# Inverting the 32x32 diagonal blocks of the delta rule: elimination on VectorE exchanged for block doubling on TensorE

## The diff under test

`take_inner` copies the blocks unnegated and with the column of the block running fastest. The inverse of each 32x32 block is then built by doubling: level 0 (pairs) is `I` minus the masked block on VectorE, and levels 1 to 4 each compute `X - X (M_lev X)`, where `M_lev` is the block under the mask of that level. For each level and each of two groups of 16 systems TensorE makes 64 matmuls of 32x32 for `Y = M_lev X` and 64 for `Z = X Y` (`small`), ScalarE copies `Y` out of PSUM, VectorE subtracts `Z` and transposes the result. GpSimd masks the blocks of levels 2 to 4. The masks are five new constants of 32 columns. The rest of the stage is as before.

```diff
--- before.py
+++ after.py
@@ -93,6 +93,9 @@
     out["dft_nsin64"] = twice((-np.sin(ang) / 8).astype(np.float32))
     out["upto"] = (a[:, None] <= a[None, :]).astype(np.float32)
     out["later_pos"] = np.where(a[None, :] <= a[:, None], 0.0, -NEG).astype(np.float32)
+    for lev in range(5):
+        m = level_mask(lev, True)
+        out[f"inner{lev}"] = np.concatenate([m[32 * r:32 * r + 32, 32 * r:32 * r + 32] for r in range(4)], axis=0)
     out["eye32"] = np.tile(np.eye(32, dtype=np.float32), (4, 1))
     out["sooner_neg"] = np.where(a[:, None] <= a[None, :], 0.0, NEG).astype(np.float32)
     for d, later_free in enumerate((True, False)):
@@ -1915,10 +1918,8 @@
         def blocks(ap, n):
             return ap.rearrange("p (e n) -> p e n", n=n)
 
-        lanes = ring[:, spare[0], 0:1024]
-        rank1 = ring[:, spare[0], 1024:2048]
+        ml = ring[:, spare[0], :].rearrange("p (l n) -> p l n", l=4)
         inner, xt32, x32, y32 = (ring[:, spare[1], 1024 * i:1024 * i + 1024] for i in range(4))
-        inner_turned = inner.rearrange("p (i e) -> p e i", e=NE)
         pair64 = cv[:, 4:8, :].rearrange("p a n -> p (a n)")
         u_v = ring[:, spare[0], 0:2048].rearrange("p (h c n) -> p h c n", h=GH, c=TT)
         w_t = ring[:, spare[0], 2048:4096].rearrange("p (a n) -> p a n", a=4)
@@ -2093,7 +2094,7 @@
                     act.wait_ge(mt_set, h + 1)
                     for r in range(4):
                         q = slice(32 * r, 32 * r + 32)
-                        last = act.mul(inner_turned[q, TT * h:TT * h + TT, :], c4(mt[:, h, :])[q, :, q], -1.0)
+                        last = act.copy(blocks(inner, 32)[q, TT * h:TT * h + TT, :], c4(mt[:, h, :])[q, :, q])
                     last.then_inc(inner_set, 1)
 
                 exps(0)
@@ -2113,13 +2114,17 @@
 
         NG2 = 2
         W = 512
-        x_set2, t_set = sem("x_set2"), sem("t_set")
+        m_set, i_set, y_done, y_out, z_done, x_set2, t_set = (
+            sem(n) for n in ("m_set", "i_set", "y_done", "y_out", "z_done", "x_set2", "t_set"))
         sub_done, sub_out, cross_done, corner_set, side_set, full_set, zero_set = (
             sem(n) for n in ("sub_done", "sub_out", "cross_done", "corner_set", "side_set", "full_set", "zero_set"))
         y6_done, y6_a, y6_v, z6_done = sem("y6_done"), sem("y6_a"), sem("y6_v"), sem("z6_done")
 
         def part(ap, g):
             return ap[:, g * W:(g + 1) * W]
+
+        def mask32(lev, n):
+            return C(f"inner{lev}").rearrange("p (o n) -> p o n", o=1).to_broadcast([P, n, 32])
 
         x64 = blocks(pair64, 64)
         xt_all = XT.rearrange("p h (c n) -> p (h c) n", c=TT)
@@ -2130,10 +2135,14 @@
             @block.gpsimd
             def _(pool):
                 pool.memset(x64[0:64, :, :], 0.0).then_inc(zero_set, 1)
+                for lev in range(2, 5):
+                    for g in range(NG2):
+                        pool.tensor_tensor(blocks(part(ml[:, lev - 1, :], g), 32), blocks(part(inner, g), 32),
+                                           mask32(lev, 16), ALU.mult).then_inc(m_set, 1)
                 pool.wait_ge(zero_set, 1)
                 for g in range(NG2):
                     es = slice(16 * g, 16 * g + 16)
-                    pool.wait_ge(t_set, g + 1)
+                    pool.wait_ge(t_set, 2 * 4 + g + 1)
                     for r in range(2):
                         q = slice(32 * r, 32 * r + 32)
                         last = pool.tensor_copy(x64[q, es, q], x_b[q, es, :])
@@ -2142,22 +2151,20 @@
             @block.vector
             def _(dve):
                 link = chain(dve, "inner_chain")
-                row = lanes.rearrange("p (i j) -> p i j", j=32)
+                eye = C("eye32").rearrange("p (o n) -> p o n", o=1).to_broadcast([P, 16, 32])
                 for g in range(NG2):
-                    link(dve.transpose(part(lanes, g), part(inner, g)))
-                for j in range(1, 31):
-                    n = 31 - j
-                    step = rank1[:, 0:n * j].rearrange("p (i k) -> p i k", k=j)
-                    link(dve.tensor_tensor(step, row[:, j + 1:32, j:j + 1].to_broadcast([P, n, j]),
-                                           row[:, j:j + 1, 0:j].to_broadcast([P, n, j]), ALU.mult))
-                    link(dve.tensor_tensor(row[:, j + 1:32, 0:j], row[:, j + 1:32, 0:j], step, ALU.add))
-                link(dve.memset(lanes[:, 0:1024:33], 1.0))
-                turned = xt32.rearrange("p (e i) -> p i e", i=32)
-                for g in range(NG2):
-                    dve.transpose(turned[:, 16 * g:16 * g + 16, :], row[:, 16 * g:16 * g + 16, :]).then_inc(x_set2, 1)
-                dve.wait_ge(x_set2, NG2)
-                for g in range(NG2):
+                    link(dve.tensor_tensor(blocks(part(xt32, g), 32), blocks(part(inner, g), 32), mask32(0, 16), ALU.mult))
+                    link(dve.tensor_tensor(blocks(part(xt32, g), 32), eye, blocks(part(xt32, g), 32), ALU.subtract))
                     dve.transpose(part(x32, g), part(xt32, g)).then_inc(t_set, 1)
+                    dve.tensor_tensor(blocks(part(ml[:, 0, :], g), 32), blocks(part(inner, g), 32), mask32(1, 16),
+                                      ALU.mult).then_inc(i_set, 1)
+                for lev in range(1, 5):
+                    for g in range(NG2):
+                        n = 2 * (lev - 1) + g + 1
+                        dve.wait_ge(z_done, n)
+                        dve.tensor_tensor(part(x32, g), part(x32, g), bank(2 * g + 1), ALU.subtract).then_inc(x_set2, 1)
+                        dve.wait_ge(x_set2, n)
+                        dve.transpose(part(xt32, g), part(x32, g)).then_inc(t_set, 1)
                 for g in range(NG2):
                     es = slice(16 * g, 16 * g + 16)
                     dve.wait_ge(cross_done, g + 1)
@@ -2177,6 +2184,10 @@
 
             @block.scalar
             def _(act):
+                for lev in range(1, 5):
+                    for g in range(NG2):
+                        act.wait_ge(y_done, 2 * (lev - 1) + g + 1)
+                        act.copy(part(y32, g), bank(2 * g)).then_inc(y_out, 1)
                 for g in range(NG2):
                     act.wait_ge(sub_done, g + 1)
                     for a in (1, 3):
@@ -2208,8 +2219,28 @@
 
             @block.tensor
             def _(pe):
+                def small(b, g, lhs, rhs):
+
+                    for e in range(16 * g, 16 * g + 16):
+                        for r in range(4):
+                            q = slice(32 * r, 32 * r + 32)
+                            at = b * 512 + 32 * (e % 16)
+                            last = pe.matmul(psum[q, at:at + 32], lhs[q, e, :], rhs[q, e, :], start=True, stop=True)
+                    return last
+
+                for lev in range(1, 5):
+                    for g in range(NG2):
+                        if lev == 1:
+                            pe.wait_ge(i_set, g + 1)
+                        else:
+                            pe.wait_ge(m_set, 2 * (lev - 2) + g + 1)
+                        pe.wait_ge(t_set, 2 * (lev - 1) + g + 1)
+                        small(2 * g, g, blocks(ml[:, lev - 1, :], 32), x_b).then_inc(y_done, 1)
+                    for g in range(NG2):
+                        pe.wait_ge(y_out, 2 * (lev - 1) + g + 1)
+                        small(2 * g + 1, g, xt_b, y_b).then_inc(z_done, 1)
                 for g in range(NG2):
-                    pe.wait_ge(t_set, g + 1)
+                    pe.wait_ge(t_set, 8 + g + 1)
                     for e in range(16 * g, 16 * g + 16):
                         for a in (0, 2):
                             src, dst = slice(32 * a, 32 * a + 32), slice(32 * a + 32, 32 * a + 64)
```

## The program it belongs to

```python
def gated_delta_rule_chunked(q, k, v, g, beta):
    '''S_t = exp(g_t) S_{t-1} (I - beta_t k_t k_t^T) + beta_t v_t k_t^T,  o_t = S_t q_t / sqrt(dk).
    q, k: (B, T, H, DK) unit-norm; v: (B, T, H, DV); g (log decay <= 0), beta: (B, T, H).
    Chunked form: within-chunk UT transform via unit lower-triangular solve, scan over chunks.'''
    f32 = jnp.float32
    b_sz, t_len, n_h, dk = q.shape
    dv = v.shape[-1]
    c = GDN_CHUNK
    n_chunks = t_len // c

    def chunks(a):
        a = a.astype(f32).reshape((b_sz, n_chunks, c, n_h) + a.shape[3:])
        return jnp.moveaxis(a, (1, 3), (0, 2))

    qc = chunks(q) * (dk ** -0.5)
    kc = chunks(k)
    vc = chunks(v)
    bc = chunks(beta)
    gc = jnp.cumsum(chunks(g), axis=-1)
    incl = jnp.tril(jnp.ones((c, c), bool))
    strict = jnp.tril(jnp.ones((c, c), bool), -1)
    decay = jnp.exp(jnp.where(incl, gc[..., :, None] - gc[..., None, :], -jnp.inf))
    kb = kc * bc[..., None]
    m_low = jnp.where(strict, jnp.einsum('nbhik,nbhjk->nbhij', kb, kc) * decay, 0.0)
    a_mat = m_low + jnp.eye(c, dtype=f32)
    u = lax.linalg.triangular_solve(a_mat, vc * bc[..., None], left_side=True, lower=True, unit_diagonal=True)
    w = lax.linalg.triangular_solve(a_mat, kb * jnp.exp(gc)[..., None], left_side=True, lower=True, unit_diagonal=True)
    attn = jnp.einsum('nbhik,nbhjk->nbhij', qc, kc) * decay

    def step(state, inp):
        q_c, k_c, u_c, w_c, attn_c, g_c = inp
        v_new = u_c - jnp.einsum('bhck,bhkv->bhcv', w_c, state)
        o_c = (jnp.einsum('bhck,bhkv->bhcv', q_c * jnp.exp(g_c)[..., None], state)
               + jnp.einsum('bhij,bhjv->bhiv', attn_c, v_new))
        g_last = g_c[..., -1:]
        state = (state * jnp.exp(g_last)[..., None]
                 + jnp.einsum('bhck,bhcv->bhkv', k_c * jnp.exp(g_last - g_c)[..., None], v_new))
        return state, o_c

    s0 = jnp.zeros((b_sz, n_h, dk, dv), f32)
    _, o = lax.scan(step, s0, (qc, kc, u, w, attn, gc))
    return jnp.moveaxis(o, (0, 2), (1, 3)).reshape(b_sz, t_len, n_h, dv)
```

## Baseline

| what | value |
|---|---|
| time, median of 3 | 2563.9 us (2560.68 to 2566.12) |
| profiled execution: its own time / its span | 2563.9 / 2561.0 us |
| busy in the span: PE, PEld, DVE, ACT, POOL | 91%, 69%, 39%, 29%, 6% |
| TensorE instructions in the records (matmuls / weight loads) | 13050 / 13050 |
| bytes on the queue `q8 instruction`, whole span | 1.69 MB in 103 packets |
| 1186 to 1190 us: granted TensorE clock, PE busy | 1.00, 2.23 of 4 us |
| 1190 to 1194 us | 1.00, 0 of 4 us |
| 1194 to 1198 us | 0.51, 0 of 4 us |
| 1198 to 1225 us: clock, PE busy, DVE busy | 0.50, 0 of 27 us, 23.97 of 27 us |
| 1225 to 1230 us: clock, PE busy | 0.50, 4.88 of 5 us |
| 1300 to 1305 us / 1330 to 1340 us: clock | 0.50 / 1.00 |

### Its profile

How to read it: one execution, slowest core, us unless ns; L and a number is a source line. 1 busy time by engine, 2 the same in 40 slices (tenths; PEclk the granted TensorE clock), 3 DMA queues, 4 the chain that set the end, 5 groups by cost and what they waited for, 6 DMA issues and landing times. The chain is left out here.

```text
span 2561.0 us, 30975 instructions
## 1 busy us (share of the span) xinstructions
PE 2343.2 (91%) x13050; PEld 1772.9 (69%) x13050; DVE 1009.0 (39%) x1724; ACT 738.6 (29%) x1239; POOL 152.3 (6%) x189
## 2 busy tenths in 40 slices
PE   6978999888999999994889999999987997999997
PEld 3535655667888877884767888887855556788885
DVE  2013356334333326746234433423336663442333
ACT  2123311223222223314223322412103552341331
POOL 0003200000000000002000000000022440000000
PEclk8989999889999998987569999999996999999999
DMA  7020013411232122100021222212110004122210
GB/s 296 37 86 33 1 67 124 174 66 66 83 115 99 74 75 98 67 34 1 2 99 66 99 99 99 99 69 95 72 33 1 2 2 164 66 99 99 99 66 33
DMA packets 17114, 195.88 MB, mean 76 GB/s; under 512 B 2000, under 2 KB 3152, under 8 KB 5072
## 3 DMA queue, kind: packets, MB, share of 16 engines
q1 hardware_dynamic: 15824, 189.67, 19.7%
q10 hardware_dynamic: 1152, 4.23, 0.4%
HBM read 189.70 MB, written 2.10 MB: 75 GB/s over the span
## 5 line engine op out<-in xcount | busy, mean ns | idle before, releaser
L1636 DVE TENSOR_TENSOR wsp_mlp<-ring,wsp_mlp 128x1024 fp32r<-128x1024 f32 x128 | 156.8, 1225 | 437.5 <-ACT wsp_mlp L1598 437.5
L1598 ACT CAST wsp_mlp<-ring 128x1024 fp32r<-128x1024 f32 x128 | 134.3, 1049 | 348.7 <-PE psum L1583 344.3
L1580 PE MATMUL psum<-hs_mlp,wsp_mlp 128*128 128x512 f32 x512 | 201.4, 393 | 8.1 <-DVE hs_mlp L1469 8.1
L1580 PE MATMUL psum<-acts_mlp,wsp_mlp 128*128 128x512 f32 x512 | 202.4, 395 | 0.0
L1582 PE MATMUL psum<-hs_mlp,wsp_mlp 128*128 128x512 f32 x512 | 201.1, 393 | 0.0
L1583 PE MATMUL psum<-hs_mlp,wsp_mlp 128*128 128x512 f32 x512 | 200.9, 392 | 0.0
L1582 PE MATMUL psum<-acts_mlp,wsp_mlp 128*128 128x512 f32 x512 | 199.2, 389 | 0.0
L1583 PE MATMUL psum<-acts_mlp,wsp_mlp 128*128 128x512 f32 x512 | 199.2, 389 | 0.0
L1636 DVE TENSOR_TENSOR wsp_ffn<-ring,wsp_ffn 128x1024 fp32r<-128x1024 f32 x66 | 80.9, 1225 | 236.5 <-ACT wsp_ffn L1598 236.5
L423 PE MATMUL psum<-hsev,wspev 128*128 128x512 f32 x672 | 158.2, 398 | 3.9 <-DVE wspev L403 3.9
L423 PEld LDWEIGHTS psum<-hsev,wspev 128*128 128x128 f32 x672 | 129.6, 193 | 32.1 <-DVE wspev L403 4.7
(11 more groups left out here) (419 smaller groups left out, 3940.0 us busy)
## 6 DMA issues: line engine op xcount, KB each, us to landing
ring<-weights SPq DMA_DIRECT2D x85, 2048.0 KB, 8.2
ring<-weights SPq DMA_DIRECT2D x3, 1024.0 KB, 5.2
xT<-xin SPq DMA_DIRECT2D x2, 1024.0 KB, 7.1
cst<-consts ACTq DMA_DIRECT2D x1, 1841.0 KB, 13.9
ring<-weights SPq DMA_DIRECT2D x1, 1280.0 KB, 5.9
mixT<-ctxin ACTq DMA_DIRECT2D x1, 1024.0 KB, 15.4
ring<-weights SPq DMA_DIRECT2D x2, 512.0 KB, 3.5
arena<-arena_low SPq DMA_DIRECT2D x8, 128.0 KB, 2.4
```

The costliest lines, as they stand in the source:

```text
L1580: pe.matmul(tile_bank(g, j), w_hi, src[:, 0, k0 + i, :], start=(first and i == 0), stop=False)
L1598: act.copy(wsp[:, q % 2, 0, :], raw_view(q)).then_inc(s["w_hi"], 1)
L1636: dve.tensor_tensor(wsp[:, q % 2, 1, :], raw_view(q), wsp[:, q % 2, 0, :].bitcast(F32), ALU.subtract).then_inc(s["w_lo"], 1)
```

## Forecast, written ahead of the run

VectorE's elimination was taken to bound the stretch, with 26.4 us on the path while TensorE idles. The terms +32 - 4 + 1 were put near +28, so 2592 us, range 2566 to 2602.

## Timing with the edit

The kernel now needs 1.1% more time.

| | before | after |
|---|---|---|
| time, median | 2562.3 us (2556.3 to 2566.1, 4 runs) | 2590.0 us (2582.0 to 2596.2, 4 runs) |
| ratio to before, 95% interval | | 1.0108, 1.0073 to 1.0145 |
| profiled execution: its own time / its span | 2563.9 / 2561.0 us | 2596.7 / 2594.9 us |
| TensorE matmul records | 13050 | 15098 |
| queue `q8 instruction` | 103 packets, 1.69 MB | 120 packets, 1.97 MB |

The kernel became slower by 27.7 us in the median; between the two profiled executions the span grew by 33.9 us. All of this lies between ScalarE's copies ahead of the changed stage and the end of the joins behind it: the first matmul behind the joins (the products with `kbg`) starts at 1281.74 us where it started at 1247.86, 33.9 us later, and that distance stays the same up to the last VectorE line, within the rounding (2586.8 against 2553.0 us).

What follows compares the result with a forecast made beforehand.

Steps and rivals of the forecast that it cites:

- +32 for the stage: Stretch of the old VectorE elimination: 16 batches at 3.7 us, 59 us in place of 26.4.
- -4 for ScalarE: ScalarE's block copies: 32 pieces at 419 ns fall to an estimated 270 with runs; of 4.8 us, 4 counted.
- +1 behind it: Batches following the changed stretch: they lose about 1 us more to the supply of instructions.
- the supply of TensorE's instructions: New small matmuls: one 16 KB packet, about 64 float32 matmuls, every 3.7 us; 16 batches take 59 us.
- The step from one gap and three packets to a rate: Kernel before: packets 3.6 and 3.9 us apart and 1.17 us of "issue" in line 2226, read as 3.7 us a packet.
- The bound by arithmetic: New small matmuls: about 1.7 us a batch, 6.9 us a level, 31 us for the stretch with 2.8 us ahead.
- the start and the head start: Changed stretch: 2.8 us more for masks and transposes on VectorE at the start, 3 us less for instructions loaded ahead.
- The way to a faster kernel: Changed stretch: supply keeps up, clock returns to full, about 5 us a level, some 23 in all; near 2556 us, chance 0.07.

## Looking back

### Why the prediction was right, and where some of its terms were short

The forecast was a slower kernel by 28 us, 2592 us; measured were 2590.0 us against 2562.3, a ratio of 1.0108 (1.0073 to 1.0145). The direction and the cause were right. That 27.7 us lies so near to 28 is partly luck: the forecast's terms (+32 for the stage, -4 for ScalarE, +1 behind it) add up to +29, and in the profiled execution the same three came to +33.9.

**The main cause is the supply of TensorE's instructions.** The elimination that the change took away had held TensorE for 26.35 us. In its place came 1024 matmuls of 32x32, and TensorE gets these at 64 in about 3.7 us: bursts of 1.93 us, then gaps of 1.5 to 2.0 us that end with "issue" and with no other engine, one packet of 16 KB on the instruction queue to each burst, each gap some nine records inside a batch, behind its wait for the other engines. With the 1024 matmuls put alone beside the old elimination, with nothing to wait for, the stream took 57.3 us and the kernel 2592.6 us. With half of the matmuls left out the gaps went and the kernel took 2563.9 us, 0.2% above the kernel before, which took 2560.4 us beside it. With twice the columns in each matmul, at a clock that went up to its full level there, the bursts were 1.94 us, the gaps stayed and the kernel took 2590.2 us.

**The step from one gap and three packets to a rate held.** The prediction had read the rate off the kernel before: three packets 3.6 and 3.9 us apart, 16 KB each, and one idle stretch of 1.17 us in the midst of a line with nothing to wait for. It took 3.7 us for 64 matmuls from this; 3.70 was measured over 14 bursts, and the 1024 matmuls put alone brought 16 packets more, 64 to a packet. The Trainium skill, "Runtime: NRT & Kernel Launch", section "Instruction fetch mechanics", says that the instructions come in blocks of 16 KiB, 256 of them, fetched while the block before is executed, and that a crossing is mostly hidden. The packets here have that size, and 64 matmuls with four instructions each (two records of a matmul, two of a weight load) make 256; but the crossing isn't hidden in this stage, it costs 1.5 to 2.0 us each time, and the measurement decides.

**The bound by arithmetic was rightly set aside.** 1.7 us a batch was the estimate from two blocks of the array at work; with four the burst took 1.93 us with its tail, so the blocks do work side by side. Sixteen such bursts would have been 31 us in place of the 61.5 that the stage took.

**Another reading of the same rate falls by the trace.** 64 matmuls are 128 records, and 3.7 us for 128 is 29 ns each. The Trainium skill, "TensorE: Matmul & The Clock Gate", section "Wait — 56ns, not 53.3ns?", states that one matmul never starts less than about 25 ns after another; by it a batch would be an estimated 3.2 us of steady issue. Here 128 records fit into one burst of 1.93 us, about 15 ns each, and the rest is a gap; so the trace does not agree, the measurement decides, and no steady floor for one matmul makes the time here.

**The term for the stage was some 2.5 us short, and the step that failed is the start and the head start.** Counted were 59 us for the stage: 2.8 to begin, 59 for sixteen batches, and 3 less for what is loaded ahead. In the profiled execution it was 61.5 us: 3.75 to begin, and from the first small matmul to the join 57.8 us, only 1.4 below sixteen times 3.7. In the preparation that masks the blocks for the first level, VectorE's operations with two inputs took 0.83 to 1.58 us beside GpSimd's products, all but the first, against 0.65 to 0.69 alone; so it took 8.2 us, and TensorE stood 2.58 us ahead of its second batch. With GpSimd's products held back until it was done, the preparation took 5.4 us, the first matmul came after 2.8 us as counted, and the stage took 58.4 us, 2.0 of the 3.1 us less being gained before the third full burst. That run shows the cause, and not the order of the rows: the first of the stretched operations begins 1.0 us before GpSimd's first product in the record. In the stream of 1024 matmuls alone the head start was worth 1.9 us, 57.3 against 59.2. The Trainium skill, "SBUF — State Buffer", section "Who interferes with whom", says that a VectorE instruction with two inputs in SBUF contends with a GpSimd instruction that reads SBUF; the trace agrees, since the transposes with their one input stayed at 0.71 us in the same stretch while the operations with two were stretched.

**ScalarE's part came as counted.** The prediction had 4 us for ScalarE's copies of the blocks ahead of the stage, for being written in runs in place of scattered; they took 294 ns each against 419. From the first of these copies to VectorE's start of the stage it was 16.56 us after (1178.17 to 1194.73) and 20.57 before (1178.20 to 1198.77), so 4.0 us were gained, as forecast. That the layout did it is not shown by a run, for the change also made a plain copy of a multiplication by -1; in the kernel before, though, such a multiplication of 32x512 elements out of PSUM took 586 ns and a copy within SBUF 613.

**The joins behind the stage lost more than counted:** from their first matmul to the next stage 25.5 us against 22.7, so 2.8 us where the prediction counted 1. Their own small matmuls now come out of the same starved stream: TensorE stood 3.2 us in "issue" there, 1.81 of them right at the start, where it was 1.2 before. The profiled sum is +35.2 for the stage, +2.8 behind it and -4.0 ahead of it, 33.9 us before rounding. The median of the runs moved by 27.7 us; the spread of single runs, 2582.0 to 2596.2 us, is wider than the 6 us between these two figures, and the profiled execution, at 2596.7 us, lies just above it.

**The way to a faster kernel did not open.** It had needed a supply that keeps up and a clock that returns to full. The granted clock stayed at 0.50 through the changed stage. In the run with twice the columns it did go to 1.00, and the batches still came every 3.57 us with 1.3 to 2.0 us of idle time in each, so the clock alone would hardly have brought the time back.

### What to carry to other kernels

Before a chain on VectorE is exchanged for many tiny matmuls, count TensorE's instructions as well as their columns: here 64 float32 matmuls of 32x32 held 1.93 us of work and cost 3.7 us, so a stream is paid by its instructions when its work for one packet is shorter than the packet's own time. One idle stretch marked "issue" in the midst of a line, with packets on the instruction queue at even distances around it, was enough here to read that price from the kernel before. And masks that are not needed yet are better put on GpSimd behind VectorE's two-input operations than beside them: that took the preparation from 8.2 to 5.4 us, though no gain in the whole kernel's time was shown.

### What the runs showed of the hardware that was not expected

- Granted clock: with 32 columns in each small matmul it stayed at 0.50, its lower level of 1.2 GHz, all through the changed stage (0.50 from 1203 to 1250 us), though TensorE was busy for half of that time. With half of the matmuls left out, two blocks of the array at work and no gaps, it was busy for 21.61 of 22 us (1203 to 1225 us) and 23.78 of 25 us (1225 to 1250 us), and the clock stayed at 0.50 there too. With four blocks and 64 columns, after a batch of 3.53 us and two together of 6.05 us, it rose to 1.00 (2.4 GHz) and stayed there from 1212 to 1253 us, with bursts of 1.94 us and gaps of up to 1.95 us between them.
- The pace of the instruction packets hardly depends on that clock: 3.57 us at 1.00, and at 0.50 3.70 us in the changed kernel and 3.62 us with GpSimd's products held back. What within a packet's time is latency, and whether more than one could be under way, was not tried.
- Four 32x32 blocks of the array at once take nearly the time of two: 64 matmuls in a burst of 1.93 us with four, 32 of them in 1.92 us with two.
